# Dividing banded attention's probabilities before their transposes instead of the output after them

**Profiler page.** The page is one execution under the profiler, slowest core; times in us unless marked ns, Lnnn a source line. Parts: engine busy times, 40 slices in busy tenths (PEclk is TensorE's granted clock), DMA queues, the critical chain, the costliest instruction groups (busy, mean ns, idle before and its releaser), DMA issues.

```text
span 2194.6 us, 28744 instructions
## 1 busy us (share of the span) xinstructions
PE 2161.1 (98%) x11234; PEld 1817.6 (83%) x11234; DVE 1574.7 (72%) x1930; ACT 970.5 (44%) x1723; POOL 604.4 (28%) x340
## 2 busy tenths in 40 slices
PE   8999999999999999999999999999999999999998
PEld 7888887888888888788888888878888888877887
DVE  5499887865449988786455998778654699878853
ACT  4333325863333333585332343268533333337841
POOL 2122233441122232353111232225311222323520
PEclk9999999999999999999999999999999999999999
DMA  5111121043111112114312111201522111120122
GB/s 184 58 39 44 39 63 49 20 138 128 68 60 47 44 39 63 39 21 169 106 58 67 39 44 39 72 30 31 178 96 77 39 46 47 39 63 30 39 73 96
DMA packets 61860, 143.72 MB, mean 65 GB/s; under 512 B 25856, under 2 KB 26368, under 8 KB 61728
## 3 DMA queue, kind: packets, MB, share of 16 engines
q1 hardware_dynamic: 61728, 141.90, 19.9%
HBM read 123.97 MB, written 17.91 MB: 65 GB/s over the span
## 4 chain that ended last, share of the span: by engine, by line
PE 89%; DVE 4%; ACT 3%; DMA 2%; POOL 1%; issue 1%; SPq 0%; DVEq 0%; ACTq 0%
PE ps L568 48%; PE ps L841 15%; PE ps L789 6%; PE ps L825 4%; PE ps L804 4%; PE ps L673 2%; PE ps L647 2%; PE ps L661 2%; DVE accC L1471 2%; DMA reciprocal_sums<-brc 1%; PE ps L722 1%; PE ps L289 1%; PE ps L766 1%; PE ps L578 1%; ACT PTb L1257 1%
## 5 line engine op out<-in xcount | busy, mean ns | idle before, releaser
L568 PE MATMUL ps<-hT,stat 128*128 128x512 f32 x4416 | 1052.9, 393 | 0.8 <-DVE Qst L1390 0.8
L568 PEld LDWEIGHTS ps<-hT,stat 128*128 128x128 f32 x4416 | 817.2, 188 | 164.4 <-issue 2.9
L917 POOL TENSOR_TENSOR stat<-raw,stat 128x1024 fp32r<-128x1024 f32 x92 | 250.2, 2720 | 867.7 <-ACT stat L1085 867.7
L1471 DVE SCALAR_TENSOR_TENSOR accC<-uC,parT,accC 128x1024 f32<-128x1024 f32 x240 | 421.4, 1793 | 2.6
L841 PE MATMUL ps<-woR,catR 128*128 128x512 f32 x1488 | 342.4, 390 | 0.0
L841 PEld LDWEIGHTS ps<-woR,catR 128*128 128x128 f32 x1488 | 277.9, 188 | 56.9
L1654 DVE TENSOR_REDUCE bnb<-ps 128x1 f32<-128x1024 f32 x128 | 156.7, 1224 | 63.8 <-PE ps L789 63.0
L1390 DVE TENSOR_TENSOR PTb<-ps,PTb 128x512 fp32r<-128x512 f32 x256 | 163.7, 681 | 17.7 <-ACT PTb L1257 17.0
L1257 ACT ACTIVATE PTb<-ps 128x512 fp32r<-128x512 f32 x256 | 138.9, 595 | 78.8 <-PE ps L804 76.6
L825 PE MATMUL ps<-PTb,Vb 128*128 128x256 f32 x1024 | 151.5, 292 | 0.0
L1249 ACT ACTIVATE Pb<-ps,bnb 128x1024 f32<-128x1024 f32 x128 | 143.2, 1119 | 15.7 <-DVE bnb L1654 15.5
(11 more groups left out here) (201 smaller groups left out, 2765.8 us busy)
## 6 DMA issues: line engine op xcount, KB each, us to landing
raw<-w_in SPq DMA_DIRECT2D x100, 512.0 KB, 3.6
y<-xs SPq DMA_DIRECT2D x31, 512.0 KB, 2.7
raw<-w_out SPq DMA_DIRECT2D x24, 512.0 KB, 3.6
xs<-x SPq DMA_DIRECT2D x16, 512.0 KB, 3.6
xs<-y SPq DMA_DIRECT2D x16, 512.0 KB, 3.6
xd<-x SPq DMA_DIRECT2D x8, 512.0 KB, 9.2
ropeT<-rope SPq DMA_DIRECT2D x4, 1024.0 KB, 5.9
rbc<-latent_factors SPq DMA_DIRECT2D x8, 512.0 KB, 5.2
```

The source lines that it names most:

```text
L568: last = mm(ps[:, 2 * (c % 2) + h, cols], w[:, a, k, :], hT[:, h, b, k, cols], start=(k == 0 and (a, b) == (0, 0)), stop=(k == KD - 1 and ...
L917: pool.tensor_tensor(dst[:, 1], src, dst[:, 0].bitcast(F32), ALU.subtract).then_inc(q["wlo"], 1)
L1471: last_tap[j] = conv.add(stt(accC[:, j, :], uC[:, j, t:t + T], w, accC[:, j, :], ALU.mult, ALU.add))
```

**Timings so far.**

| | us |
|---|---|
| median of 3 runs | 2196.38 |
| their range | 2195.8 to 2196.59 |
| span of the profiled execution | 2194.6 |
| PE busy | 2161.1 (98%) |
| PEld busy | 1817.6 (83%) |
| DVE busy | 1574.7 (72%) |
| ACT busy | 970.5 (44%) |
| POOL busy | 604.4 (28%) |

**Computes.**

```python
def _windowed_gqa(q, k, v, sink, rel_bias):
    ...
    sc = jnp.where(valid[None, :, None, None], sc + bias, NEG)
    m = jnp.maximum(jnp.max(sc, axis=-1, keepdims=True), sink_l)
    e = jnp.exp(sc - m)
    p = e / (jnp.sum(e, axis=-1, keepdims=True) + jnp.exp(sink_l - m))
    o = jnp.einsum('bnkgqj,bnjkd->bnqkgd', p.astype(vb.dtype), vb)

def _mla_mixer(q_lat, kv_lat, k_rope, g_q, w_q_up, g_kv, w_kv_up, cos, sin):
    q = (_rmsnorm(q_lat, g_q) @ w_q_up).reshape(bsz, s, MLA_HEADS, MLA_NOPE + MLA_ROPE)
    ...
```

**Change tried.** VectorE adds the sink's part to the sums, takes two reciprocals for each row, and multiplies the probabilities in place by them, ahead of the unit's filter taps. The transposes wait for this and stand one block of the chunk later (behind block 5 instead of block 4). The wide reciprocals, their transpose and the multiplication of the output are gone, and the two additions of the output write its place directly. The query up projection's last product uses 128 rows instead of 64, so it adds the product of the low parts of both.

```diff
--- before.py
+++ after.py
@@ -169,7 +169,6 @@
         Pd = at("Pd", [P, 2, 384], F32, r_p)
         PTd = at("PTd", [P, 2, 768], F32R, r_p + 3 * K)
         tmpD = at("tmpD", [P, P], F32, r_p + 9 * K)
-        drx = at("drx", [P, P], F32, r_p + 9 * K + 512)
         Vb = at("Vb", [P, NT, HEADS, 2, HD], F32R, r_big)
         PTb = at("PTb", [P, 2, 2, NT, 256], F32R, r_big + 16 * K)
         Pb = at("Pb", [P, 2, T], F32, r_big + 48 * K)
@@ -236,6 +235,7 @@
         dnm = sm("dnm", 4)
         dsm = sm("dsm", 4 * NT)
         dex = sm("dex", 4 * NT)
+        drc = sm("drc", 4 * NT)
         bnb = sm("bnb", NB)
         bsm = sm("bsm", NB)
         brc = sm("brc", NB)
@@ -303,7 +303,7 @@
                  "chi_ok": 2, "clo_ok": 2, "st_b": 2, "bsq_ok": 3, "bsum_ok": 1, "bstat_ok": 2, "brs_ok": 2,
                  "dst_hi": HEADS, "dst_lo": HEADS, "kd_hi": 4, "kd_lo": 4, "vt_mm": 1, "vd_hi": 1, "vd_lo": 1,
                  "lat_st": 32, "lat_ld0": 16, "lat_ld1": 16, "lat_hi": 3, "lat_lo": 3, "kr_ok": 1, "ke_hi": 1, "ke_lo": 1, "ko_ok": 1, "zero_ok": 2,
-                 "ds_mm": NU, "dm_ok": NU, "de_ok": NU, "dr_ok": NU, "dt_mm": NU,
+                 "ds_mm": NU, "dm_ok": NU, "de_ok": NU, "dr_ok": NU, "dn_ok": NU, "dt_mm": NU,
                  "dpt_hi": NU, "dpt_lo": NU, "do_mm": NU, "do_tmp": NU, "do_ok": NU,
                  "vb_hi": NT, "vb_lo": NT, "qr_ok": 1, "qr_hi": 1, "qr_lo": 1,
                  "k_hi": HEADS, "k_lo": HEADS, "q_hi": HEADS, "q_lo": HEADS, "qrope_ok": HEADS, "pw_mm": 2, "pw_ok": 2, "wx_ld": 32,
@@ -651,7 +651,7 @@
                     def d_transpose(u):
                         n, kv = DU[u]
                         _, nk, _ = keys(n)
-                        pe.wait_ge(*got("de_ok", u + 1))
+                        pe.wait_ge(*got("dn_ok", u + 1))
                         if u >= 1:
                             pe.wait_ge(*got("do_ok", u))
                         else:
@@ -665,9 +665,7 @@
                     def d_out(u):
                         n, kv = DU[u]
                         k0, nk, _ = keys(n)
-                        pe.wait_ge(*got("dr_ok", u + 1))
                         pe.wait_ge(*got("dpt_lo", u + 1))
-                        tr(ps[:, 6, 0:P], drx[:, :], ident[:, :])
                         for b in range(nk):
                             for part in range(2):
                                 last = mm(ps[:, 7, 256:512], Vd[:, k0 + b, kv, :, :],
@@ -690,8 +688,6 @@
                         project(name, halves, range(2, 5))
                         if name == "cvb0":
                             v_transposes()
-                        if 0 <= u < NU:
-                            d_transpose(u)
                         if name == "dg1":
 
                             pe.wait_ge(*got("bstat_ok", 2))
@@ -706,7 +702,10 @@
                         if name == "bg1":
                             pe.wait_ge(*got("crs_ok", 1))
                             spread(bank45, crs).then_inc(q["st_cp"], 1)
-                        project(name, halves, range(5, 7))
+                        project(name, halves, range(5, 6))
+                        if 0 <= u < NU:
+                            d_transpose(u)
+                        project(name, halves, range(6, 7))
                         if name in B_SQ:
 
                             j = B_SQ[name]
@@ -717,10 +716,10 @@
 
                     def q_up(name, col):
                         wait_pair(C[name])
-                        for kt, a, b, rows in ((0, 0, 0, P), (0, 0, 1, P), (0, 1, 0, P), (1, 0, 0, P), (1, 1, 0, QR - P)):
+                        for kt, a, b in ((0, 0, 0), (0, 0, 1), (0, 1, 0), (1, 0, 0), (1, 1, 0)):
                             for h in range(2):
-                                last = mm(chunk_ps(name)[:, h * HALF:(h + 1) * HALF], wup[0:rows, a, kt, col:col + P],
-                                          qlR[0:rows, kt, b, h * HALF:(h + 1) * HALF],
+                                last = mm(chunk_ps(name)[:, h * HALF:(h + 1) * HALF], wup[:, a, kt, col:col + P],
+                                          qlR[:, kt, b, h * HALF:(h + 1) * HALF],
                                           start=((kt, a, b) == (0, 0, 0)), stop=((kt, a) == (1, 1)))
                         last.then_inc(q["ch_done"], 1)
 
@@ -1497,13 +1496,18 @@
                                 accum_out=dnm[:, s2 + g:s2 + g + 1])
                         last.then_inc(q["dm_ok"], 1)
 
-                    def d_recip(u):
+                    def d_normalise(u):
+                        n, kv = DU[u]
+                        _, nk, _ = keys(n)
                         c = slice(2 * u, 2 * u + 2)
                         dve.wait_ge(*got("de_ok", u + 1))
                         own.add(tt(dsm[:, c], dsm[:, c], dex[:, c], ALU.add))
                         own.wait()
-                        dve.reciprocal(drx[:, :].rearrange("p (g d) -> p g d", d=HD),
-                                       dsm[:, c].unsqueeze(2).broadcast_to([P, 2, HD])).then_inc(q["dr_ok"], 1)
+                        dve.reciprocal(drc[:, c], dsm[:, c]).then_inc(q["dr_ok"], 1)
+                        dve.wait_ge(*got("dr_ok", u + 1))
+                        for g in range(2):
+                            last = ts(Pd[:, g, 0:nk * P], Pd[:, g, 0:nk * P], drc[:, 2 * u + g:2 * u + g + 1], None, ALU.mult)
+                        last.then_inc(q["dn_ok"], 1)
 
                     def d_lo(u):
                         n, kv = DU[u]
@@ -1515,10 +1519,9 @@
                     def d_combine(u):
                         n, kv = DU[u]
                         dve.wait_ge(*got("do_tmp", u + 1))
-                        own.add(tt(tmpD[0:HD, :], ps[0:HD, 7, 256:384], tmpD[0:HD, :], ALU.add))
-                        own.add(tt(tmpD[HD:P, :], ps[HD:P, 7, 384:512], tmpD[HD:P, :], ALU.add))
-                        own.wait()
-                        tt(cat[:, 6 + kv, n * P:(n + 1) * P], ps[:, 6, 0:P], tmpD[:, :], ALU.mult).then_inc(q["do_ok"], 1)
+                        y_ = cat[:, 6 + kv, n * P:(n + 1) * P]
+                        tt(y_[0:HD, :], ps[0:HD, 7, 256:384], tmpD[0:HD, :], ALU.add)
+                        tt(y_[HD:P, :], ps[HD:P, 7, 384:512], tmpD[HD:P, :], ALU.add).then_inc(q["do_ok"], 1)
 
                     def latent_norm(j):
                         rows = (P, QR - P, P)[j]
@@ -1541,6 +1544,8 @@
                             evacuate(CHUNKS[c - 1])
                         if 1 <= u <= NU:
                             d_combine(u - 1)
+                        if 0 <= u < NU:
+                            d_normalise(u)
                         if p == 0 and CHUNKS[c] == "dv":
                             dve.wait_ge(p_bias, 16)
                             own.add(dve.tensor_scalar(bias[:, :, :], bias[:, :, :], 1 / D_SCALE, None, ALU.mult))
@@ -1558,7 +1563,6 @@
                             taps_done += TAPS_AT[c]
                         if 0 <= u < NU:
                             d_lo(u)
-                            d_recip(u)
                         if CHUNKS[c] in B_SQ:
                             j = B_SQ[CHUNKS[c]]
                             dve.wait_ge(*got("st_b", j + 1))
```

**Outcome.** The kernel now needs 1.3% more time.

| | before | after |
|---|---|---|
| median, us | 2196.26 (4 runs) | 2225.41 (4 runs) |
| range, us | 2195.8 to 2196.59 | 2224.46 to 2226.21 |
| ratio to before, 95% interval | | 1.0131 [1.0119, 1.0143] |
| span of the profiled execution, us | 2194.6 | 2222.7 |
| PE busy, us | 2161.1 | 2158.1 |

A forecast was written before the change was run, and what follows sets the result against it. TensorE, 98% busy, was taken to bound the kernel, with VectorE only just keeping up in banded attention. Gains of 18 us against stalls of 17 us summed to -1 us: 2195 us, between 2185 and 2206.

The forecast's parts named there:

- gains of 18 us: On TensorE: about 14 us from removed transposes, 1.4 us of reciprocal waits, 3 us from the query up projections.
- stalls of 17 us: Banded attention: seven or eight units a pass lose 0.4 to 0.85 us each, some 4.2 us a pass, four passes.
- the transposes of the reciprocals are worth 14 us: Output product on TensorE: removing the transpose saves the 0.23 us before the next weight load, over 64 units.
- The 1.4 us of waits for the wide reciprocals: TensorE's waits for the wide reciprocal, 1.4 us in all, were to disappear with it.
- The query up projection gives 3 us: Sixteen query up projections on TensorE, ten products each falling from 2.63 to 2.4 us, counted as 3 us.
- the reason for the discount: Query up projections: at most 4 to 5 us, counted as 3 because VectorE is waited for just behind them.
- VectorE must wait for the exponentials: Ahead of the filter taps: both exponentials end at 705.65 us, while the taps had started at 704.82.
- the division takes 1.0 us: VectorE ahead of the taps: sum, narrow reciprocal and two multiplications of about 0.3 us each, some 1.0 us in all.
- the loop of a five-tap unit becomes 13.5 us: From output product to output product: about 13.5 us in a five-tap unit, where TensorE alone needs 12.93.
- The transposes should find their rows ready: Transposes on TensorE, one block of columns later: divided rows should be ready, so no stall was counted.
- The later place of the transposes does no harm: Transposes moved one block of columns later: they should find their rows ready, with no loss counted.
- The direction called strongest against the forecast: Multiplications and taps run slower beside GpSimd, each five-tap unit losing 1 us or more, ending near 2206 us; slower had chance 0.28.

**Why the prediction was wrong.**

It said 2195 us, gains of 18 us against stalls of 17 us; measured were 2225.41 us against 2196.26. **The main cause is that the division on VectorE put a wait and 1.0 us of work ahead of taps and low parts on which TensorE depends, with nothing to spare, and that the shift let GpSimd begin ahead of VectorE in two units of each pass. The stalls came to about 37 us, the gains to 7.6 us.** Both were undone without taking back the division: one filter tap ahead of it brought 2225.4 down to 2199.5 us, and GpSimd held back as well brought it to 2189.6 us, 0.25% below the kernel before. The forecast missed by 30 us in three terms: the gains were 10.4 us smaller than counted, the stalls at the output products 5.6 us larger, and the 14.2 us at the transposes were counted as nothing.

Point by point:

1. **TensorE bounds the kernel; the transposes of the reciprocals are worth 14 us.** The mechanism holds, the size does not. Taking out these transposes alone (the output's scaling is then left out) gave 2189.4 against 2195.1 us, 5.7 us. The term was read from two weight loads 0.23 us apart. But a unit that waits for nothing shrank only from 13.17 to 13.04 us, 0.13 us, and a unit in which VectorE comes last shrank by less (the one behind group A's first gate from 13.41 to 13.37 us); the six loads of the output product, which took 0.77 us behind the small transpose, take 0.89 us directly behind a product of 512 columns. The gap between two loads was not the time that the line cost. The 1.4 us of waits for the wide reciprocals, counted among the gains, stayed 1.4 us in that run and were not measured by themselves.

2. **The query up projection gives 3 us.** Alone it gave 1.9 us (2193.4 against 2195.3). Right in kind, and so is the reason for the discount: with this part alone the products right behind it waited 2.3 us for VectorE, where they had waited 0.7.

3. **VectorE must wait for the exponentials, the division takes 1.0 us, and the loop of a five-tap unit becomes 13.5 us.** Right: VectorE waited 1.11 us, divided in 1.06 us, and the loop measured 13.61 us. The wait's place is by itself enough for a large loss: with that wait put into the kernel before, and no work added, it took 2214.7 us, 19.6 us more. In the changed kernel, one tap in the gap took the waits at the output products from 15.0 to 0.8 us and 25.9 us off the time. The 3.0 us of waits at the scores (L647) are of this kind too: 2.3 us with the wait alone, none with one tap ahead. The forecast had 17 us for all this; the ledger below has 23 us. The longest loops were priced too low: the forecast allowed at most 0.85 us a unit, but in pass 2 the unit of chunk 7 took 14.00 us, and 12.80 us in the kernel with both cures.

4. **"The transposes should find their rows ready": this step failed.** In fourteen units a pass they did. In the two units of each pass with group A's filter they did not: 12.2 us of waits, and 14.2 us of time, as holding GpSimd back in just these units showed (2211.2 against 2225.4 us). The forecast had added up VectorE's instructions there at the durations of the kernel before. Those hid a condition: the filter's last product (1.28 us) began 0.57 us ahead of GpSimd's low parts. Counted from the unit's first output load on TensorE, the change moved VectorE's product 0.4 us later (from 3.97 to 4.36 us) and GpSimd's subtraction 0.2 us earlier (from 4.54 to 4.31 us), by about the 0.23 us that the removed transpose's load had stood ahead. GpSimd then began 0.05 us ahead and the product took 3.42 us. VectorE's total busy time stayed at 1574.7 us: the hold-up used to fall into the filter taps, behind the division's place, where it delayed no transpose (two taps took 3.76 us in that unit before and 2.48 us after; all 240 taps 421.4 and 403.9 us).

   It is the collision that does it and not the order of the two instructions: with the division moved ahead of that product, the hold-up struck the division's addition of 128x2 (2.36 us instead of 0.16) and the time was 2222.7 us. And it struck where the division was no part of the kernel: in the kernel before without the transposes of the reciprocals, with the output's multiplication taking its operand from SBUF and not from PSUM, it took 1.82 us in such a unit instead of 0.30 us and the time rose from 2189.4 to 2204.8 us.

   The Trainium skill, "SBUF — State Buffer", section "SBUF: two separate sides", says that VectorE and GpSimd share one pair of ports as an exclusive lock, which a GpSimd instruction, or a VectorE instruction in a two-port mode or with two SBUF inputs (against a GpSimd instruction that reads SBUF), holds for its whole length when it starts first, the other being blocked. These traces agree: whichever began first had its bare time (1.28 us for VectorE, 2.39 us for GpSimd) and the other the rest of it on top, and the addition and the multiplication that read PSUM kept 0.29 us beside GpSimd's pass before. The division's multiplications, with one SBUF input, are held up too: 2.56 us instead of 0.42 in the kernel with both cures.

5. **The later place of the transposes does no harm.** Right, it saves: with them one block earlier the changed kernel took 2245.6 us, 20.2 us more. Of these 11 us are longer waits at the transposes, and the rest is TensorE's granted clock, which after stalls of 2.7 to 3.1 us there fell to half (1.2 GHz) in six stretches of 20.5 us together. In the changed kernel, with stalls of 1.7 us at most, it stayed at full speed until the last 2 us.

The ledger: 7.6 us gained (5.7 + 1.9), 14.2 us lost at the transposes, and 29.2 + 7.6 - 14.2 = 22.6 us lost elsewhere, a remainder. The traces give the same unit by unit. Against the kernel before without its transposes of the reciprocals, in pass 2, the stretch from the first output product to the last is 207.1 us instead of 198.0: the two filter units lose 3.4 us and the other thirteen intervals 5.7 us, in four passes 13.5 and 22.9 us. The forecast had 4.2 us a pass for the latter and nothing for the former. The terms are not strictly additive: one tap ahead took 25.9 us off alone, and both edits took off 35.8 us where their single effects add up to 40.1 us.

The direction called strongest against the forecast, slower multiplications and taps beside GpSimd, was the right partner in the wrong place. Taps beside GpSimd took 8.2 us as before; the instruction ahead of the division was the one to suffer.

**What to carry to other kernels.**

An engine that is off the critical path on average (VectorE, 72% busy) is on it wherever its list holds an instruction on which the bounding engine waits; ahead of such an instruction count the waits that an insertion brings, not only its work, and fill them from the list with work that nobody waits for. Durations of VectorE instructions that read SBUF and nothing in PSUM, with one tensor or two, hold only for their place against GpSimd's passes: before shifting VectorE by some tenths of a microsecond, look for the margin by which it begins ahead of GpSimd, and who waits behind it. When a change loses although its parts gain, look for the collision first, since the change itself may be sound: this one, with a tap moved and one wait on GpSimd, is faster than where it started.

**What the runs showed of the hardware.**

- VectorE and GpSimd hold each other up wholly, in either order: VectorE's product of 128x1023 took 1.28 us when first and 3.42 us when GpSimd began 0.05 us ahead; GpSimd's pass took 2.39 us when first and 2.96 to 3.32 us when second. Even an addition of 128x2 took 2.36 us, and a multiplication of 128x384 with one tensor input 2.56 us instead of 0.42.
- The same multiplication of 128x128 took 0.29 us with one operand in PSUM and up to 2.21 us with both in SBUF, beside GpSimd: 15.4 us of the kernel's time.
- A transpose of 128x128 between products of 512 and 256 columns cost TensorE 0.13 us in a unit that waits for nothing, and all 64 of them 5.7 us, 0.09 us each, though the weight loads beside it stood 0.23 us apart.
- Products on 64 of the 128 rows are no cheaper: making 32 of them full took 1.9 us off.
- TensorE's granted clock fell to half at the end of six of eight stalls of 2.7 to 3.1 us: with such a drop a unit of 16.22 us became 17.82 us. Stalls of 1.4 and 1.7 us at the same place left it at full speed.
